# Decoder step on one core: first halves of both output projections split ahead, Sqrt table loaded early, column spreading by transposes, two weight rests moved to VectorE

**Profile.** The page is one execution under the profiler, slowest core; times in us unless marked ns, Lnnn a source line. Parts: engine busy times, 40 slices in busy tenths (PEclk is TensorE's granted clock), DMA queues, the critical chain, the costliest instruction groups (busy, mean ns, idle before and its releaser), DMA issues. The chain is left out here.

```text
span 2151.2 us, 41955 instructions
## 1 busy us (share of the span) xinstructions
PE 2038.1 (95%) x16136; PEld 1877.0 (87%) x16136; DVE 1264.8 (59%) x1870; ACT 774.4 (36%) x1162; POOL 223.0 (10%) x103
## 2 busy tenths in 40 slices
PE   6789999999999999989979999999999989989995
PEld 4579999999999999989979999998888855569995
DVE  2687777777777777887768520323444332229776
ACT  3143333333333333454545332224445421114542
POOL 0100000000000000000023333333112200001001
PEclk9999999999999999999989999999999999999997
DMA  9955566556555556634554222334222357742457
GB/s 358 401 185 192 198 205 210 184 198 209 204 199 192 191 195 206 246 124 140 161 216 167 79 69 89 118 107 163 73 83 64 107 186 223 239 147 80 131 160 209
DMA packets 133470, 371.59 MB, mean 173 GB/s; under 512 B 13378, under 2 KB 40898, under 8 KB 131074
## 3 DMA queue, kind: packets, MB, share of 16 engines
q1 hardware_dynamic: 132226, 367.93, 50.5%
q0 software_dynamic: 1152, 2.36, 0.6%
HBM read 342.45 MB, written 27.79 MB: 172 GB/s over the span
## 5 line engine op out<-in xcount | busy, mean ns | idle before, releaser
L675 POOL TENSOR_TENSOR w_lo<-w_raw,w_hi 128x1024 fp32r<-128x1024 f32 (+1 forms) x91 | 215.7, 2371 | 1735.1 <-ACT w_hi L1264 1735.1
L1320 ACT ACTIVATE w_hi<-w_raw 128x1024 fp32r<-128x1024 f32 x180 | 190.5, 1059 | 341.1 <-PE ps L783 186.7
L1785 DVE TENSOR_TENSOR w_lo<-w_raw,w_hi 128x1024 fp32r<-128x1024 f32 x184 | 225.3, 1224 | 121.7 <-ACT w_hi L1320 118.3
L779 PE MATMUL ps<-operand_hi,w_hi 128*128 128x288 f32 x1080 | 289.9, 295 | 0.0
L779 PE MATMUL ps<-operand_lo,w_hi 128*128 128x288 f32 x1080 | 289.7, 294 | 0.0
L779 PE MATMUL ps<-t_hi,w_hi 128*128 128x288 f32 x992 | 272.8, 301 | 4.9 <-DVE c_v L1916 2.8
L779 PE MATMUL ps<-t_lo,w_hi 128*128 128x288 f32 x992 | 267.8, 296 | 0.0
L779 PEld LDWEIGHTS ps<-operand_hi,w_hi 128*128 128x128 f32 x1080 | 202.8, 188 | 0.1
L779 PEld LDWEIGHTS ps<-operand_lo,w_hi 128*128 128x128 f32 x1080 | 202.8, 188 | 0.0
L1264 ACT ACTIVATE w_hi<-w_raw 128x1024 fp32r<-128x1024 f32 (+1 forms) x91 | 92.8, 1020 | 297.9 <-PE ps L720 186.3
L779 PEld LDWEIGHTS ps<-t_hi,w_hi 128*128 128x128 f32 x992 | 187.1, 189 | 14.5 <-issue 11.2
(11 more groups left out here) (324 smaller groups left out, 3879.3 us busy)
## 6 DMA issues: line engine op xcount, KB each, us to landing
w_raw<-wstream SPq DMA_DIRECT2D x177, 512.0 KB, 3.5
ada_ring<-adastream SPq DMA_DIRECT2D x114, 512.0 KB, 4.7
a<-wstream SPq DMA_DIRECT2D x90, 512.0 KB, 4.7
s<-wstream SPq DMA_DIRECT2D x45, 512.0 KB, 3.4
ada_first_ring<-adastream SPq DMA_DIRECT2D x36, 512.0 KB, 9.9
ada_third<-adastream SPq DMA_DIRECT2D x32, 512.0 KB, 6.5
page_t<-pages SPq DMA_DIRECT2D x48, 320.0 KB, 3.3
page_latent<-pages SPq DMA_DIRECT2D x56, 256.0 KB, 3.0
```

Source lines behind the costliest of these rows:

```text
L675: pool.tensor_tensor(WL[:, n.slot, 0:width], WR[:, n.slot, 0:width], WH[:, n.slot, 0:width].bitcast(F32), ALU.subtract).then_inc(w_lo_read ...
L779: pe.matmul(PS[:, bank, 0:HALF], WH[:, c.slot, k * P:(k + 1) * P], x(k), start=(first and k == 0 and x is hi), stop=False, skip_group_chec ...
L1320: act.activation(WH[:, c.slot, :], raw, ACT.Copy).then_inc(w_hi_ready, 1)
L1785: dve.tensor_tensor(WL[:, c.slot, :], raw, WH[:, c.slot, :].bitcast(F32), ALU.subtract).then_inc(w_lo_ready, 1)
```

**Timings so far.**

| | us |
|---|---|
| median of 3 runs | 2155.77 (2154.01 to 2156.13) |
| profiled execution | 2153.03, span 2151.2 |
| PE busy | 2038.1 (95%) |
| DVE busy | 1264.8 (59%) |
| ACT busy | 774.4 (36%) |
| POOL busy | 223.0 (10%) |
| granted TensorE clock, mean | 0.98 |

**Computes.**

```python
# layer 0: gated short convolution
h = rms_norm(x, g_pre) * (1 + scale) + shift          # scale, shift, gate from silu(c) @ w_ada
b_g, c_g, v, z = split(h @ conv_w_in, 4)
y = b_g * conv3(c_g * v) * silu(z)
x = x + gate * rms_norm(y @ conv_w_out, g_post[0])     # first output projection
# shared latent keys and values
ckv, kpe = split(rms_norm(x, kv_g_in) @ kv_w_down)
# layer 1: latent attention over ckv (prompt: causal; samples: 8 cached pages each)
qa, z = split(h1 @ mla_w_in);  q = rms_norm(qa) @ w_uq
o = attention(q, ckv, kpe) @ w_kv_up_v * silu(z)
x = x + gate * rms_norm(o @ mla_w_out, g_post[1])      # second output projection
```

**Change tried.** Eight edits, all around the two output projections. (1) In the convolution's last unit on VectorE, the rests of the first feature half stand earlier, and the first difference (block (0, 0)) moves out of `pair_begin` to the place right behind them (`mix_first`). (2) Ahead of the second projection, the splits of the first feature half are taken out of the place behind all 16 heads: a = 0 (no samples in it) as soon as the attention's last transposes are done, a = 1 after 8 heads; `wv_ring`, `q_lat` and two others get places that allow it. TensorE's wait for the heads' evacuation stands ahead of the second plain chunk only. (3) The rest of the second difference moves from behind the second weight's rest to `pair_begin`. (4) The rests of the latent weights' first two chunks are taken by VectorE. (5) A Sqrt on one column stands in each projection's last unit, so the table is loaded there. (6) The spreading uses `transpose`. (7) Stage 0's first tile is multiplied straight from PSUM, ahead of ScalarE's copy. (8) `pair_half(y, 1)` stands behind the last evacuation, and ScalarE's rounding of the second latent chunk ahead of the last scaling.

```diff
@@ memory
-        QLAT = at("q_lat", po + 12544, [P, CT, NB, P])
-        QPS = at("q_rope_sample", po + 16640, [ROPE, NB, H, NS])
+        QLAT = at("q_lat", po + 14336, [P, CT, NB, P])
+        QPS = at("q_rope_sample", po + 12544, [ROPE, NB, H, NS])
...
-        WV = at("wv_ring", po, [P, G, CT * VD])
+        WV = at("wv_ring", xo + 4608, [P, G, CT * VD])
@@ gpsimd
-            pool.wait_ge(w_lo_ready, W_KV)
+            pool.wait_ge(w_lo_ready, W_KV + 2)
...
@@ tensor, column_rstd
-                    last = pe.matmul(PS[:, 6 + a, o:o + P], RC[:, 8 + b:9 + b].broadcast_to([P, P]), ident, start=True, stop=True)
+                    last = pe.transpose(PS[:, 6 + a, o:o + P], RC[:, 8 + b:9 + b].broadcast_to([P, P]), ident)
@@ tensor, plain_pair
                 plain_part(first, (0, 1), (B11, B12), True, split, early)
+                if free:
+                    pe.wait_ge(*free)
                 plain_part(first + 1, (2, 7), (B11, B12), True, split, early)
...
-            plain_pair(Chunk(W_OUT), o_ready)
+            plain_pair(Chunk(W_OUT), o_ready, (so_evac, H + SO_BEGUN))
@@ scalar, pair_stage
+                act.activation(RC[:, 7:8], RC[:, 6:7], ACT.Sqrt)
                 pair_square(y, q, 0, 0)
...
-                pair_scale(y, q, 1)
                 if y == 0:
                     round_w(Chunk(W_KV + 1))
+                pair_scale(y, q, 1)
...
-            act.wait_ge(cols_made, 2)
+            act.wait_ge(normed, 1)
             act.activation(halves(R1[:, :]), PS[:, 6:8, 0:HALF], ACT.Copy).then_inc(rstd_out, 1)
@@ scalar, ahead of projection 1
+            act.wait_ge(olt_done, NB)
+            for h in range(2):
+                split_high(0, 0, h, o_hi)
+            act.wait_ge(so_evac, H // 2 + SO_BEGUN)
+            for h in range(2):
+                split_high(0, 1, h, o_hi)
             act.wait_ge(so_evac, H + SO_BEGUN)
-            for a in range(2):
-                for h in range(2):
-                    split_high(0, a, h, o_hi)
@@ vector, unit (last)
+                if last:
+                    y_low(0, 0, 0)
                 dve.wait_ge(w_used, operand(m, u, 4).at(1))
                 dve.tensor_tensor(C22[v][:, :], PS[:, b, 0:HALF], P1[v][:, :], ALU.add).then_inc(part_evac, 1)
+                if last:
+                    y_low(0, 0, 1)
                 part_lo(operand(m, u, 6), RA22[:, :])
                 if last:
-                    y_low(0, 0, 0)
-                    y_low(0, 0, 1)
+                    y_low(0, 1, 0)
+                    y_low(0, 1, 1)
...
                     part_lo(Chunk(W_PLAIN), WR[:, 0, :])
-                    y_low(0, 1, 0)
-                    y_low(0, 1, 1)
+                    mix_first(0)
@@ vector, pair_begin
                 dve.wait_ge((y_ready, o_ready)[y], 8)
-                mix_out((0, 0), (0, 1), (0, 0))
                 mix_out((0, 1), (1, 1), (0, 1))
...
                 part_lo(pair_operand(y, 1, 0), RA11)
+                mixed_out(1, 1, 1, 7 + 4 * y, 11 + 4 * y)
@@ vector, last pair's sums
-                    pair_half(y, 1)
+                    if y == 0:
+                        part_lo(Chunk(W_KV), WR[:, W_KV % 2, :])
...
+                if q == PAIRS - 1:
+                    pair_half(y, 1)
@@ vector, residual
-                    dve.tensor_tensor(halves(B1[:, c]), halves(B1[:, c]), r, ALU.mult).then_inc(normed, 1)
-                    if n:
-                        add(n - 1)
+                    if n == 1:
+                        dve.wait_ge(rstd_out, 1)
+                    factor = r if n else PS[:, 6:8, 0:HALF]
+                    dve.tensor_tensor(halves(B1[:, c]), halves(B1[:, c]), factor, ALU.mult).then_inc(normed, 1)
+                    if n != 1:
+                        add(max(n - 1, 0))
@@ vector, ahead of projection 1
-            loop(0, H // G, 0, sample_gate)
+            for h in range(2):
+                o_low(0, 0, h)
+            loop(0, H // G // 2, 0, sample_gate)
+            dve.wait_ge(so_evac, H // 2 + SO_BEGUN)
+            for h in range(2):
+                o_low(0, 1, h)
+                loop(H // G // 2 + h, H // G // 2 + h + 1, 0, sample_gate)
             dve.wait_ge(so_evac, H + SO_BEGUN)
-            for a in range(2):
-                for h in range(2):
-                    o_low(0, a, h)
+            mix_first(1)
```

More of the change, by code:

```diff
@@ L680, in _ @@
                 rest(Chunk(1, 2, i), CH2)
-            pool.wait_ge(w_lo_ready, W_KV)
+            pool.wait_ge(w_lo_ready, W_KV + 2)
             assert (W_PAIR2 - W_KV) % 2
-            with pool.Fori(0, (W_PAIR2 - W_KV) // 2) as i:
-                rest(Chunk(W_KV, 2, i))
-                rest(Chunk(W_KV + 1, 2, i))
+            with pool.Fori(0, (W_PAIR2 - W_KV) // 2 - 1) as i:
+                rest(Chunk(W_KV + 2, 2, i))
+                rest(Chunk(W_KV + 3, 2, i))
             rest(Chunk(W_PAIR2 - 1))
@@ L918, in _, with plain_pair @@
             B12 = [lambda k: BH[:, k, :], lambda k: BL[:, k, :]]
-            def plain_pair(first, split):
+            def plain_pair(first, split, free=None):
                 early, late = ((1, 2), (3, 4)), ((5, 7), (6, 8))
                 plain_part(first, (0, 1), (B11, B12), True, split, early)
+                if free:
+                    pe.wait_ge(*free)
                 plain_part(first + 1, (2, 7), (B11, B12), True, split, early)
@@ L1893, in split_low, with mix_out, mix_first @@
                 dve.tensor_tensor(dst, part_block(B1, kh, a, lo, HK // 2), hi.bitcast(F32), ALU.subtract).then_inc(done, 1)
+            def mix_out(out, x, y):
+                dve.tensor_tensor(part_block(B1, *out), part_block(B1, *x), part_block(B1, *y), ALU.subtract).then_inc(t_raw, 1)
+                raws[0] += 1
+                dve.wait_ge(t_raw, raws[0])
+            def mix_first(y):
+                dve.wait_ge((y_ready, o_ready)[y], 4)
+                mix_out((0, 0), (0, 1), (0, 0))
             def unit(m, u, consume, last=False, first=False):
@@ L1987, in _ @@
             dve.sem_inc(gain_ready, 1)
-            def mix_out(out, x, y):
-                dve.tensor_tensor(part_block(B1, *out), part_block(B1, *x), part_block(B1, *y), ALU.subtract).then_inc(t_raw, 1)
-                raws[0] += 1
-                dve.wait_ge(t_raw, raws[0])
             def mixed_out(kind, kh, a, hi, raw):
@@ L2126, in _ @@
             column_rstd(1)
-            dve.wait_ge(rstd_out, 1)
             residual(halves(R1[:, :]), range(KT), co, 0, x1_ready, rest_xg)
```

6 lines of the change are left out of this document (3 added, 3 removed).

**After the run.**

| | before | after |
|---|---|---|
| median | 2156.34 (6 runs, 2154.01 to 2157.9) | 2147.18 (6 runs, 2143.56 to 2148.89) |
| profiled execution | 2153.03, span 2151.2 | 2148.06, span 2146.2 |
| granted TensorE clock, mean | 0.98 | 0.98 |

The account below looks back on a forecast made before the run. TensorE is busy 95% of the span, so time is won only where it stands still or runs at lower clock. 2.2 + 0 + 6.7 - 0.8 + 1.4 = 9.5 us off 2155.77 gives 2146.3; range 2141.3 to 2151.0.

Parts of the forecast that it names:

- Start of the first projection: VectorE's chain loses a 2.57 us difference, so the third product begins 2.2 us sooner (0 to 2.6).
- The price at the front: Last convolution unit: two splits of 1.29 us ahead of an evacuation delay the first plain chunk by 0.4 us (0 to 2.6).
- rival (d): Last convolution unit: VectorE stands at a split for tiles brought back by DMA, delaying everything behind; slower, chance 0.03.
- End of the first projection: TensorE's restart some 5 us earlier is hidden by waits for parked tiles and a weight: 0 us (0 to 4).
- Rival (a): First projection's end is delayed by TensorE and VectorE, not transfers; up to 4 us more gained, 2142.3; chance 0.10.
- the cover: First projection's end: DMA transfers of parked tiles and the next weight that hide any faster work there.
- Start of the second projection: Early splits remove a 3.2 us stop and its half clock and shorten VectorE's chain: 6.7 us (3.2 to 7.5).
- the collisions with GpSimd: Second projection's start: two VectorE operations slowed beside GpSimd, 1.5 and 2.1 us before, then 0.7 to 2.1 and 1.3.
- rival (b): VectorE's chain decides the second start through worse GpSimd collisions and ScalarE's roundings; about 6 us gained, 2149.8; chance 0.16.
- The clock behind it: Second projection's start: low clock may follow a later evacuation stop of about 2.2 us: -0.8 us (-1.7 to 0).
- End of the second projection: Six fewer spreading passes give 1.3 us, the earlier table load 0.1: 1.4 us.

Follow-up runs that it names:

- undo_table: The changed kernel without the early Sqrt, so ScalarE loads the table at the root; 2142.28 us (one run).
- undo_mix0: The changed kernel with the first projection's first difference back behind all splits, the splits left early; 2146.01 us, ratio 0.9962 against the kernel before.
- undo_low0: The changed kernel with the last convolution unit's early splits and the first difference both put back; 2146.73 us, ratio 0.9961 against the kernel before.
- undo_ends: The changed kernel with edits 4 to 8, those at the projections' ends, undone; 2146.52 us, ratio 0.9960 against the kernel before.
- sp_order: The changed kernel with the last parking and next weight ahead of three other transfers in SP's queue at the first projection's end; 2137.89 us, ratio 0.9925.
- undo_rest3: The changed kernel with edit 3 undone: the second difference's rest again behind the second weight's rest; 2145.02 us, ratio 0.9956 against the kernel before.
- undo_split2: The changed kernel with the second projection's first-feature-half splits put back behind all 16 heads; 2151.99 us, ratio 0.9986 against the kernel before.

**Why the prediction was right, and where it was off.**

**The sum.** The stages of the two profiled executions give 9.4 us and the medians 9.2, for 9.5 predicted. Forecast and range held; none of the rivals came about as a whole. But single terms were off in both directions, and part of the agreement is luck. Taken over all executions that have the edits in question, against the one of before, the terms are 2.0 (first start), 0.4 (first end), 5.6 (second start), -1.1 (the clock behind it) and 1.5 (second end), 8.4 us in all, for 2.2, 0, 6.7, -0.8 and 1.4.

**Start of the first projection, 2.2 us (0 to 2.6): 1.8 us measured, 2.0 in the mean of the eight executions that have edit 1.** The weight's rest (3.2 to 1.2, forecast below 1) and ScalarE's 2.3 (forecast 2.7) are nearly as told. The price at the front was 0.4 us in the forecast. It is 0.8 in this execution and 0.45 in the mean of the eight, with -0.3 and 1.0 as the extremes. So the size was right and the reason was not: the forecast charged the two splits' own time, but where VectorE does not stand for the tiles the front is 0.3 us shorter than before (undo_table), and the price is VectorE's wait for a rounding of ScalarE that waits for tiles brought back by DMA, 0 to 1.24 us from execution to execution. That is rival (d)'s mechanism at the place that (d) names, at a small part of the 14 us that (d) asked for. Of the two moves that the step sets against each other, the difference out of `pair_begin` (2.57 us) and the splits to an earlier place, undo_mix0 and undo_low0 show which one pays: the splits, since only they go from a chain into idle time.

**End of the first projection, 0 us (0 to 4): 0.2 us.** Right, and shown from both sides. VectorE's wait for the parking grew from 5.1 to 6.9, and SP's issue behind the landed parking went from 1107.20 to 1108.21 in an execution whose last product stood 1.4 us later. Undoing the edits changes nothing (undo_ends), and removing the cover frees 6.8 us (sp_order). Rival (a), that up to 4 us come out although nothing touches the transfers, is refuted. Its hint, that the parking is issued by SP behind other work, was the useful one: not waits but queued transfers stood ahead.

**Start of the second projection, 6.7 us (3.2 to 7.5): 5.6 us, and the term that was off most.** The first stop and its half clock went as forecast. The third product was to start with a stop near zero; the stop is 1.7 us. The step that failed is the price of the collisions with GpSimd, "0.7 to 2.1 and 1.3", in all 2.0 to 3.4 us against 3.6 before. They cost 4.4: `mod_scale` 2.52 in place of 0.31, and two differences 7.36 in place of 5.15. I had let GpSimd's work fall on the long differences only; here it met a small operation ahead of them, which then took nearly as long as GpSimd's own. From the last head to ScalarE's rounding the chain is 37.74 us long before and 32.27 after, 5.5 us less where the forecast had 6.5. That is rival (b)'s mechanism, at 1 us where (b) asked for more than 3.

Cheaper collisions alone would not have brought the forecast's start. In sp_order `mod_scale` met nothing, and the collisions cost 3.7 us (two differences 6.82 in place of 5.15, and a difference's rest 4.53 in place of 2.55):

```profile
1926.46 0.30 DVE L1735 SCALAR_TENSOR_TENSOR mod_scale<-mod,small 128x144 f32<-128x144 f32 x1
...
1944.62 2.56 DVE L2013 TENSOR_TENSOR t_lo_out<-tiles,t_hi_out 128x2304 fp32r<-128x2304 f32 x1 [0.63 <-ACT t_hi_out L1400]
```
```profile
1932.38 4.33 POOL L676 TENSOR_TENSOR w_lo<-w_raw,w_hi 128x1024 fp32r<-128x1024 f32 x1 [2.93 <-ACT w_hi L1267]
```

Still the third product starts 33.7 us after the last head, as in the changed kernel (33.8). The 0.7 us went into a wait of VectorE for ScalarE, which had itself waited 7.2 us for a weight whose transfer came behind GpSimd's operation of 4.33 us. A second path, through GpSimd and that weight, lies close under VectorE's chain, and the prediction did not have it.

**The clock behind it, -0.8 us (-1.7 to 0): 0 in this execution, -1.1 in the mean of nine.** The forecast's "about 2.2 us" of stop before the evacuation came as a stop of 1.7 us and one of 1.9. In the changed kernel's execution and in undo_rest3 the clock stayed at 1.00 behind both. In the seven others with the same stops, a stretch at half clock began within 1 us of the second, and P2 is 145.3 to 145.4 us in place of 144.0. So the step was right, with half between 0 and 1.7 a fair choice, and the 0 is this execution's luck. With the term before it: 5.9 forecast, 5.6 in this execution, 4.5 in the mean of nine.

**End of the second projection, 1.4 us: 1.8 us.** The table is 0.17 for 0.1. The spreading is 2.56 to 0.87 us, 1.7 for 1.3. At equal clocks six passes fewer are worth 1.4 us (2.93 to 1.54 at 0.50) or 1.2 (2.60 at 0.58 to 1.38 at 0.57), so the 1.3 was right for the clock that the earlier trace rows were taken at, and the rest is the higher level that this execution happened to have. Of the rule of the Trainium skill that transposes don't raise the clock ("TensorE: Matmul & The Clock Gate", "Part 4: PE-mode transpose") no run here is a test: the six are over within 1.6 us, and they ran at 0.50 as at 1.00. The other one, the drain of about 1.38 us that "ScalarE: Activation LUTs", "What ACT_TABLE_LOAD costs", adds to each load, would have made the early table worth up to 1.4 us more; the measured 0.17 us speaks against it here, as does the 0.02 us between the load's end and the next activation.

**What stays open.** The 16 heads took 17.1 to 19.2 us in the nine executions with early splits and 19.7 and 20.1 us in the two without. The clock goes with it: 17.1 to 18.4 us at 1.00, 18.5 to 19.2 at 0.91 or 0.92, and 0.86 in the two without. So the stage does not get longer by the splits between the heads, and whether the clock is higher because of them is not shown; the median of undo_split2 is only 5.5 to 6.0 us above its neighbours, no more than S2 and P2 explain. Nor is it shown why sp_order's time falls by 8 to 9 us where its stage falls by 6.8. The long stages ahead of the projections scatter by 3 to 5 us each, only in part through the clock, and why a given stretch runs low in one execution and not in the next is not settled either.

**What to carry to other kernels.**

An operation that is moved pays only if it leaves a chain for idle time; moved along the same chain it is worth nothing, however long it is. Where an engine's faster work ends at a DMA, look at what is queued ahead of that transfer and reorder the queue first: here two lines moved in SP's order took 6.8 us off a stage (8 to 9 us of the time), nearly as much as the eight edits together, and they let the edits at that end pay. When stages are compared, end a stage behind the low-clock stretch that may follow its last stop, and look at several executions before a clock term is called nothing. When work is pulled forward, recompute which operations now meet GpSimd's, the small ones too.

**What had not been expected of the hardware.**

In these traces a VectorE operation that starts while GpSimd's subtraction of 128 x 1024 runs is held until about the end of it, be it short or long: `mod_scale` took 2.52 us where it takes 0.31 alone, so a short operation can lose as much as a long one (the differences lost 2.2 us). The same two stops of TensorE, 1.7 and 1.9 us and 8.6 us apart, were followed by half clock in seven executions (24 matmuls in 4.8 us at 0.64) and by none in two (36 in 4.8 us at 1.00). Stretches at half clock also come and go between executions in the long stages that hardly differ.
